# Making the first modulation's sums on TensorE instead of VectorE, in the opening of a ten-layer kernel

**Profiler page.** One profiled execution on the slowest core, in us unless ns is written; L12 is line 12 of the kernel. 1 busy time (PEld: TensorE's weight loads), 2 busy tenths in 40 slices (PEclk: granted clock), 3 DMA queues, 4 the chain that ended last, 5 costly groups with the idle time before them and its releaser, 6 DMA issues.

```text
span 3102.7 us, 40910 instructions
## 1 busy us (share of the span) xinstructions
PE 3059.0 (99%) x15165; PEld 2477.2 (80%) x15165; DVE 1789.9 (58%) x2456; ACT 1201.9 (39%) x1818; POOL 1021.8 (33%) x722
## 2 busy tenths in 40 slices
PE   6999999999999999999999999999999999999999
PEld 5888877788888888877788888777888887778887
DVE  6454476665446443366665455456776778575443
ACT  4333246432233222246432233465433342443332
POOL 5995000069910830000069820000899100040000
PEclk8999999999999999999999999999999999999999
DMA  7675334267733743332266634222666345343332
GB/s 253 205 209 150 94 92 124 75 192 209 207 101 117 209 122 97 94 92 74 75 183 204 205 118 131 75 62 73 205 205 200 106 129 108 98 144 98 98 92 95
DMA packets 581136, 420.53 MB, mean 136 GB/s; under 512 B 41718, under 2 KB 541253, under 8 KB 579865
## 3 DMA queue, kind: packets, MB, share of 16 engines
q1 hardware_dynamic: 542116, 287.93, 31.7%
q0 software_dynamic: 35456, 124.01, 13.6%
q10 hardware_dynamic: 3444, 7.02, 0.8%
HBM read 413.10 MB, written 8.68 MB: 136 GB/s over the span
## 4 chain that ended last, share of the span: by engine, by line
PE 94%; DVE 3%; ACT 1%; DMA 1%; issue 0%; SPq 0%; DVEq 0%; ACTq 0%
PE bank L327 29%; PE bank L329 28%; PE bank L328 28%; PE bank L1579 1%; PE bank L1608 1%; PE bank L1635 1%; DMA raw<-in_ffn_w_gu 1%; PE bank L363 1%; PE bank L365 1%; PE bank L364 1%; DVE tmp L465 1%; DVE w_lo L308 1%; PE bank L1592 0%; DVE h_lo L475 0%; DVE w_lo L299 0%
## 5 line engine op out<-in xcount | busy, mean ns | idle before, releaser
L327 PE MATMUL bank<-h_hi,w_hi 128*128 128x512 f32 x2624 | 1036.0, 395 | 7.8 <-DVE h_lo L475 4.7
L329 PE MATMUL bank<-h_hi,w_lo 128*128 128x512 f32 x2624 | 1022.9, 390 | 0.0
L328 PE MATMUL bank<-h_lo,w_hi 128*128 128x512 f32 x2624 | 1022.7, 390 | 0.0
L308 DVE TENSOR_TENSOR w_lo<-raw,w_hi 128x1024 fp32r<-128x1024 f32 x414 | 598.0, 1444 | 590.0 <-ACT w_hi L291 588.3
L291 ACT ACTIVATE w_hi<-raw 128x1024 fp32r<-128x1024 f32 x414 | 437.9, 1058 | 786.0 <-PE bank L329 786.0
L327 PEld LDWEIGHTS bank<-h_hi,w_hi 128*128 128x128 f32 x2624 | 491.8, 187 | 127.2 <-issue 15.4
L329 PEld LDWEIGHTS bank<-h_hi,w_lo 128*128 128x128 f32 x2624 | 491.7, 187 | 105.6
L328 PEld LDWEIGHTS bank<-h_lo,w_hi 128*128 128x128 f32 x2624 | 492.1, 188 | 99.6 <-issue 0.5
L766 POOL TENSOR_TENSOR mod_acc<-mod_acc,mod_w 128x1024 f32<-128x1024 f32 x168 | 441.9, 2631 | 14.7
L327 PE MATMUL bank<-hid_hi,w_hi 128*128 128x512 f32 (+1 forms) x1068 | 414.9, 388 | 0.4
L329 PE MATMUL bank<-hid_hi,w_lo 128*128 128x512 f32 (+1 forms) x1068 | 413.1, 387 | 0.0
(11 more groups left out here) (433 smaller groups left out, 3195.9 us busy)
## 6 DMA issues: line engine op xcount, KB each, us to landing
raw<-in_ffn_w_gu SPq DMA_DIRECT2D x176, 512.0 KB, 4.4
mod_w<-in_w_ada POOLq DMA_DIRECT2D x128, 512.0 KB, 4.0
mod_w<-in_mod_w POOLq DMA_DIRECT2D x96, 512.0 KB, 4.2
raw<-in_ffn_w_in SPq DMA_DIRECT2D x88, 512.0 KB, 3.8
raw<-in_ffn_w_down SPq DMA_DIRECT2D x64, 512.0 KB, 3.9
raw<-in_w_in SPq DMA_DIRECT2D x34, 512.0 KB, 3.7
raw<-in_ffn_w_out SPq DMA_DIRECT2D x32, 512.0 KB, 3.9
raw<-in_ffn_w_down SPq DMA_DIRECT2D x32, 384.0 KB, 3.3
```

The costliest lines, as they stand in the source:

```text
L308: loop(nc.vector.tensor_tensor(w_lo[:, u % 2, :], raw[:, u % 2, :], w_hi[:, u % 2, :].bitcast(F32), ALU.subtract), "split_lo", times)
L327: nc.tensor.matmul(dst, a_hi, b_hi, start=start, stop=False)
L328: nc.tensor.matmul(dst, a_hi, b_lo, start=False, stop=False)
L329: return nc.tensor.matmul(dst, a_lo, b_hi, start=False, stop=stop)
```

**Old kernel.**

| what | value |
|---|---|
| time, median of 3 runs | 3105.97 us (3105.03 to 3107.11) |
| the profiled execution, time | 3104.75 us |
| its span | 3102.7 us |
| TensorE busy | 3059.0 us, 99% |
| VectorE busy | 1789.9 us, 58% |
| ScalarE busy | 1201.9 us, 39% |
| TensorE's share of the chain that ended last | 94% |
| VectorE's share of that chain | 3% |
| granted clock, mean | 0.996 |

**Reference program.**

```python
c_act = jax.nn.silu(c)
mod = jnp.split(c_act @ w_ada[l] + b_ada[l], N_MOD, axis=-1)
h = modulate(rms_norm(x, ffn1_norm[l]), mod[0], mod[1])   # h * (1 + scale) + shift
x = x + FFN_RESIDUAL * (1 + mod[2])[:, None, :] * swiglu(h, ffn1_w_gu[l], ffn1_w_down[l])
```

**Modification.** TensorE multiplies each modulation weight tile, as it lands, by its column of `cact`: 64 products a tile, each with 32 stationary columns of the weights and one moving column, summed over the eight tiles in PSUM. The pass of VectorE over the tiles and the sum over partitions behind it are gone. The turning of the other rows of vectors and the spread of the norm stand between the tiles. The first unit's `split_hi` stays ahead of the rounding of x on ScalarE and the second's stands behind its second tile; on VectorE the two `split_lo` stand behind the second and the third `norm_scale`.

```diff
                 norm_scale(dve, key, psum[bank][:, :], m, src, gain)
+                if key == PHASES[0] and m in (1, 2):
+                    split_lo(dve)
...
                                           bias=0.0 if shift is None else shift(m)), "norm_hi", (key, m))
+                if key == PHASES[0] and m == 1:
+                    split_hi(act)
...
-        def mod_total(pe, s, j, bank):
-
-            wait(pe, "mod0_summed", (s, j))
-            for b in range(KT):
-                ins = column_sum(bank, 8 * j + b, mod_acc[:, j * D + b * P:j * D + (b + 1) * P])
-            done(ins, "mod_total", (s, j))
+        def mod_products(pe, t):
+
+            pe.wait_ge(sg.sem(f"mod0_loaded{t}"), 16)
+            for j, bank in ((1, 3), (0, 6)):
+                for b in range(KT):
+                    c = 8 * j + b
+                    for r in SUM_ROWS:
+                        w = slice(c * P + r.start, c * P + r.stop)
+                        ins = nc.tensor.matmul(psum[bank][r, c:c + 1], mod0_w[:, t, w], cact[:, t:t + 1],
+                                               start=t == 0 and b == 0, stop=t == KT - 1, skip_group_check=True)
+                if t == KT - 1:
+                    done(ins, "mod_total", (0, j))
...
-            for _ in range(LOOK):
-                split_hi(act)
+            split_hi(act)
...
-            norm_spread(pe, PHASES[0], 4)
-            pe_later(pe)
-            mod_total(pe, 0, 1, 3)
-            mod_total(pe, 0, 0, 6)
+            wait(pe, "act_c", "c")
+            for t in range(KT):
+                mod_products(pe, t)
+                if t == 4:
+                    pe_later(pe)
+                if t == 5:
+                    norm_spread(pe, PHASES[0], 4)
...
-            wait(dve, "act_c", "c")
-            acc = mod_acc[:, 0:2 * D]
-            for t in range(KT - 1):
-                dve.wait_ge(sg.sem(f"mod0_loaded{t}"), 16)
-                if t == 0:
-                    ins = nc.vector.tensor_scalar(acc, mod0_w[:, t, :], cact[:, t:t + 1], None, ALU.mult)
-                else:
-                    ins = nc.vector.scalar_tensor_tensor(acc, mod0_w[:, t, :], cact[:, t:t + 1], acc, ALU.mult, ALU.add)
-                vstep(ins)
-                if t == 5:
-                    norm_invert(dve, PHASES[0])
-            t = KT - 1
-            dve.wait_ge(sg.sem(f"mod0_loaded{t}"), 16)
-            for j in (1, 0):
-                half = acc[:, j * D:(j + 1) * D]
-                done(nc.vector.scalar_tensor_tensor(half, mod0_w[:, t, j * D:(j + 1) * D], cact[:, t:t + 1], half, ALU.mult,
-                                                    ALU.add), "mod0_summed", (0, j))
-            for _ in range(LOOK):
-                split_lo(dve)
+            norm_invert(dve, PHASES[0])
             mod_coef(dve, 0, [1], 3)
             mod_coef(dve, 0, [0], 6)
```

**Estimate beforehand.** TensorE, 99% busy, bounds the kernel; some 1.8 us plus part of the first group is kept, the clock adding or taking a little. The sum is 2.4 us: 3103.6 us, range 3101.3 to 3106.0.

**Outcome.** Run time went up by 0.56%.

The changed kernel takes 3123.22 us (median of 4 runs, 3122.4 to 3125.07), the kernel before 3106.04 us in the same comparison. The ratio is 1.0056, 95% interval 1.0044 to 1.0068: 17.2 us slower.

The account below looks back on a forecast made before the run.

Parts of the forecast that it names:

- TensorE bounds the kernel, so only the opening counts: Whole kernel: TensorE 99% busy, so the change brings only what it takes off the opening before TensorE runs without pause.
- A tile's 64 products take about 0.95 us: Modulation sums on TensorE: one tile's 64 products take about 0.95 us, from 128 sums of 32 columns in 1.89 us.
- So the coefficients stand at about 33.3 us: Opening: last tile lands at about 31.4 us, coefficients at about 33.3 us; before, the first scaling began at 37.51 us.
- The splits inside the conversion take back part of the gain: Conversion of x: VectorE's two splits, 1.23 us each, stand inside it, so not all of 4.2 us reaches TensorE.
- the first low part: First split result in the conversion: placed at 36.7 us, giving TensorE's first product 3 us earlier than before.
- the second begun: Second low part in the conversion: near 38.6 us instead of 40.37 us, 1.8 us earlier, the rest following at that pace.
- 4.2 us won at the coefficients: Opening: the earlier start of the scaling once coefficients no longer wait for VectorE's second split, only partly reaching TensorE.
- The small products may hold or raise the clock: TensorE's clock in the opening: products during loading may hold or raise it sooner, up to 1.3 us more gain.
- the other case, a rise that stays where it was: TensorE's clock: the rise from 0.50 to 0.97 stays at 43.5 us, making the gain 0.4 us less.
- The other side: fresh weights make the products several times as long, 3109 us: Modulation products: several times 0.95 us a tile, coefficients later than 37 us, near 3109 us; slower by over 0.2%: 0.02.

**Why the prediction was wrong.**

**The main cause.** The kernel became 17.2 us slower because TensorE's sums need 2048 instructions, where they had needed 256, and it executes them faster than they are fetched. It ran 64 products, 256 instructions with their loads, in 1.89 us and then stood still, at places where the program has no wait, for 14.3 us in all; one 16 KB packet of the instruction queue was moved for each such block. Over the whole kernel that queue moved 72 packets before, 79 with 1792 instructions more, 75 with 768 more (64 columns, and four tiles alone) and 73 with 256 more (128 columns): one packet more for every 256 added. While the DMA engines were full of weights (share 1.02 to 1.03) a block took 5.9 us from burst to burst, with them empty 3.5 us. With the products made on a tile of ones, without any wait for data, the pauses stayed at 4.9, 4.1, 1.6 and 1.9 us and the time at 3124.6 us. With 64 or 128 stationary columns, half and a quarter of the instructions, they vanished, but there each record also took 3.7 and 14 times as long, so these two runs gained no time. With the products of only four of the eight tiles, the same products in half the number, the loss fell from 17.2 to 5.6 us. No run changed the fetching and left the products as they were.

The Trainium skill, "Runtime: NRT & Kernel Launch", section "Instruction fetch mechanics", says that an engine's instruction memory is refilled by the sequencer's own DMA queue in blocks of 16 KiB, 256 instructions; packets and bursts here agree. It also says that instructions are dispatched more slowly than they are filled, which hides the fetch; for these products the measurement says otherwise, and it decides: 256 of their instructions ran in 1.89 us, and the next 256 began 3.5 us or more after the first.

Point by point:

- *TensorE bounds the kernel, so only the opening counts.* Right: in the traces, at TensorE's first product after the wait for the third weight unit, the loss is 18.7 us, and the rest of the span is 0.8 us shorter than before.
- *A tile's 64 products take about 0.95 us.* Wrong by a factor of two: an f32 product leaves two records, so the 128 records in 1.89 us were 64 sums. By itself this would have cost about 1 us, since a tile came only every 2.5 us.
- *So the coefficients stand at about 33.3 us.* This is the step that failed. Adding 0.95 us to the last tile's landing took for granted that TensorE can keep up the rate of one burst through all eight tiles. The rate of the burst before the change had been read from a stretch of 256 instructions behind slower work. The coefficients stood at 53.0 us, 19.7 us later than forecast; 14.3 us of it are pauses, and the products that now stand between the tiles, together 4.3 us, fell into the same queue.
- *The splits inside the conversion take back part of the gain.* Right in kind, too small in size. The first steps were close: I had the first low part ready 3.4 us behind the coefficients and the second begun 5.3 us behind them, and it was 3.2 and 4.9 us. But of 4.2 us won at the coefficients I kept 2.4 us, so 1.8 us were to be lost on the way to TensorE's steady work; from the first scaling to the first product on the third weight unit the changed kernel lost 3.2 us. Moved alone, with the sums left on VectorE, the splits made that stretch 4.2 us longer in the trace for 1.0 us won before it, and the kernel took 3107.2 us against 3105.7 us (ratio 1.0003, 0.9993 to 1.0013). By these losses some 1.0 us of the 4.2 us would have been left even with the sums in time, an estimate from the two stretches.
- *The small products may hold or raise the clock.* They did not: it was 0.50 in all windows from 26 to 63 us. I had put the other case, a rise that stays where it was, at 0.4 us; the rise came about 5 us behind TensorE's second group of full-size products, where it had come about 2 us behind it, and 1.6 us were lost after that group. The kernel before with only the splits moved had the late rise too (at 48 us, 5.9 us behind that group), and the changed kernel with the splits put first again had it 2.9 us behind: it goes with the place of the splits and not with the small products.
- *The other side: fresh weights make the products several times as long, 3109 us.* The direction and the symptom, TensorE behind the loading, were named; the mechanism was another, and the loss more than five times the 3 us of that forecast. Products on weights that had never been loaded from memory went the same way.

**What to carry to other kernels.**

Before moving work of VectorE into many small products of TensorE, count its instructions: an f32 product took four here, and where they were shorter than their fetching, 256 instructions cost 3.5 us, about 14 ns each, and 5.9 us in the stretch in which the DMA queues were full. The duration of a short burst says nothing of the rate over thousands of instructions. A pause that the profile calls "issue", in regular intervals of instructions and away from every wait, is the sign; look whether packets of the instruction queue stand between the bursts.

**What the runs showed of the hardware.**

- Wider is no way out with one moving column. A record took 15 ns with 32 stationary columns, 55 ns with 64 and 210 ns with 128, at a clock of 0.50: nearly four times for each doubling, so the same weights took twice as long each time. The records overlap: a single load lasted 157, 227 and 333 ns (medians), so that with 32 columns about ten were under way at once and with 128 one or two. Which column groups can overlap was not tested.
- The Trainium skill, "TensorE: Matmul & The Clock Gate", section "LDWEIGHTS (loading the stationary operand)", has the time of a load go in proportion to its columns. In these f32 products the duration of a load grew less than that (157, 227 and 333 ns), and the pace of the records about with the square of the columns.
- TensorE's clock stayed at 0.50 for the 128-column variant while loads and products were recorded as busy without a break, 7.00 of 7.00 us and 8.00 of 8.00 us.
- A rest of TensorE did not buy instructions in advance: after almost five microseconds at rest the first pause stood at the same place in the stream, behind 188 records in place of 189 (one run).
